# A decoder layer on eight cores: another order of TensorE's work while x arrives, one pair of banks per GLU block, halo products apart

### What is the reference?

```python
hn = rms_norm(h, pre_norm_w[l])
z = hn @ w_in[l] + b_in[l]
u_conf = z[..., 2 * D_LRU:2 * D_LRU + 2 * D_CONF]
...
v = u[..., :D_CONF] * jax.nn.sigmoid(u[..., D_CONF:])
v = causal_depthwise_conv(v, dw_w, dw_b)   # width 31
```

### What was edited?

TensorE's list while x arrives is written anew: the second tile's transposes stand ahead of the first "ua" product; the first half of GLU block 2 ("ub", then "ua", 512 columns each) stands in front of the products of the fifth and of the sixth x tile; block 2's second half comes in two pieces of 256 columns; the products of a tile for blocks 0 and 1 stand together, behind its transposes. Each of blocks 0 to 2 has one pair of banks for both of its halves and its halo product, so a second half waits for the first half's GLU, and a halo product for the second half's. The halo products, which stood together behind the own tiles, are set apart, the third behind block 3's first piece. The lists of ScalarE and VectorE are reordered to suit, tiles 9 to 16 as well. (Two helper tables further on name the semaphores that release the first banks of the next stage; they follow the new banks.)

```diff
--- before.py
+++ after.py
@@ -48,21 +48,8 @@
     return {(0, 0): 1, (1, 0): 2, (2, 0): 3, (0, 1): 4, (1, 1): 5, (2, 1): 6}[(j, h)] if j < 3 else 3 * j + h - 2
 
 
-def u_before(j, h):
-
-    if j < 2:
-        return (0, 0) if (j, h) == (1, 1) else None
-    if j == 3:
-        return (2, h)
-    return (1, h) if j == 2 else (j - 1, h)
-
-
 def u_bank(j, h):
-    if j < 2:
-        return {(0, 0): 0, (1, 0): 2, (0, 1): 4, (1, 1): 0}[(j, h)]
-    if j == 2:
-        return 0 if h == 1 else 2
-    return (2, 0, 4)[h]
...
@@ -358,8 +345,8 @@
                 e.wait_ge(S.a_tr, last + 1 + (last >= HALO))
                 e.wait_ge(S.v_tr, last + 1 + (last >= HALO))
                 h, o = i // 4, 128 * (i % 4)
-                if i == 4 and j == 1:
-                    e.wait_ge(S.a_ub if kind == "ub" else S.v_v, u_n(0, 0))
+                if i == 4:
+                    e.wait_ge(S.a_ub if kind == "ub" else S.v_v, u_n(j, 0))
                 q = win_q(kind, j)
                 win_wait(q)
                 ins = proj(q, PSB[u_bank(j, h) + (kind == "ua")][:, o:o + 128 * n].rearrange("p (q n) -> p q n", n=128),
@@ -367,22 +354,16 @@
                 if (i + n) % 4 == 0:
                     ins.then_inc(S.t_ub if kind == "ub" else S.t_ua, 1)
 
-            def ub(j, h):
-                e.wait_ge(S.a_ub, u_n(*u_before(j, h)))
-                win_wait(win_q("ub", j))
-                proj(win_q("ub", j), half(PSB[u_bank(j, h)]), own_cols(h)).then_inc(S.t_ub, 1)
-
-            def ua(j, h):
-                e.wait_ge(S.v_v, u_n(*u_before(j, h)))
-                win_wait(win_q("ua", j))
-                proj(win_q("ua", j), half(PSB[u_bank(j, h) + 1]), own_cols(h)).then_inc(S.t_ua, 1)
+            def first_half(kind, j):
+                win_wait(win_q(kind, j))
+                proj(win_q(kind, j), half(PSB[u_bank(j, 0) + (kind == "ua")]), own_cols(0)).then_inc(
+                    S.t_ub if kind == "ub" else S.t_ua, 1)
 
             def ub3(j, p):
-                if j == 3 and p == 2:
-                    e.wait_ge(S.a_ubh, 3)
-                    e.wait_ge(S.a_ub, u_n(1, 1))
+                if j == 3:
+                    e.wait_ge(S.a_ubh, p + 1)
                 else:
-                    e.wait_ge(S.a_ub, u_n(*u_before(j, p)))
+                    e.wait_ge(S.a_ub, u_n(j - 1, p))
                 if j == 3 and p == 0:
                     e.wait_ge(S.a_trh, 1)
                     e.wait_ge(S.v_trh, 1)
@@ -390,11 +371,10 @@
                 proj(win_q("ub", j), PSB[u_bank(j, p)][:, 0:352], lambda k: HNTF[:, k, 352 * p:352 * p + 352]).then_inc(S.t_ub, 1)
 
             def ua3(j, p):
-                if j == 3 and p == 2:
-                    e.wait_ge(S.v_vh, 3)
-                    e.wait_ge(S.v_v, u_n(1, 1))
+                if j == 3:
+                    e.wait_ge(S.v_vh, p + 1)
                 else:
-                    e.wait_ge(S.v_v, u_n(*u_before(j, p)))
+                    e.wait_ge(S.v_v, u_n(j - 1, p))
                 win_wait(win_q("ua", j))
                 proj(win_q("ua", j), PSB[u_bank(j, p) + 1][:, 0:352],
                      lambda k: HNTF[:, k, 352 * p:352 * p + 352]).then_inc(S.t_ua, 1)
@@ -402,16 +382,11 @@
             def halo(j):
                 e.wait_ge(S.a_tr, 9)
                 e.wait_ge(S.v_tr, 9)
-                if j > 0:
-                    e.wait_ge(S.a_ubh, j)
-                else:
-                    e.wait_ge(S.a_ub, u_n(0, 1))
-                proj(win_q("ub", j), PSB[4][:, 0:32], lambda k: HNTP[:, k, 1008:1040]).then_inc(S.t_ubh, 1)
-                if j > 0:
-                    e.wait_ge(S.v_vh, j)
-                else:
-                    e.wait_ge(S.v_v, u_n(0, 1))
-                proj(win_q("ua", j), PSB[5][:, 0:32], lambda k: HNTP[:, k, 1008:1040]).then_inc(S.t_uah, 1)
+                e.wait_ge(S.a_ub, u_n(j, 1))
+                proj(win_q("ub", j), PSB[u_bank(j, 1)][:, 0:32], lambda k: HNTP[:, k, 1008:1040]).then_inc(S.t_ubh, 1)
+                e.wait_ge(S.v_v, u_n(j, 1))
+                proj(win_q("ua", j), PSB[u_bank(j, 1) + 1][:, 0:32],
+                     lambda k: HNTP[:, k, 1008:1040]).then_inc(S.t_uah, 1)
 
 
             e.wait_ge(S.d_npre, 16)
@@ -419,41 +394,52 @@
             for b in range(4):
                 e.matmul(PSB[b], lhsT=row1[0:1, :], rhs=NROW[0:1, 512 * b:512 * b + 512], start=True,
                          stop=True).then_inc(S.t_np, 1)
+            def glu_01(i):
+                glu_part("ub", 0, i)
+                glu_part("ua", 0, i)
+                glu_part("ub", 1, i)
+                glu_part("ua", 1, i)
+
             transposes(0)
             glu_part("ub", 0, 0)
+            transposes(1)
             glu_part("ua", 0, 0)
-            transposes(1)
             glu_part("ub", 0, 1)
             glu_part("ua", 0, 1)
             glu_part("ub", 1, 0, 2)
             transposes(2)
             glu_part("ub", 0, 2)
             glu_part("ua", 0, 2)
-            transposes(3)
             glu_part("ub", 1, 2)
             glu_part("ua", 1, 0, 3)
-            for i in range(3, 8):
-                glu_part("ub", 0, i)
-                glu_part("ua", 0, i)
-                if i == 5:
-                    ub(2, 0)
-                if i < 7:
-                    transposes(i + 1 + (i == 6))
-                glu_part("ub", 1, i)
-                glu_part("ua", 1, i)
-                if i == 5:
-                    transposes(7)
-                    ua(2, 0)
+            transposes(3)
+            glu_01(3)
+            transposes(4)
+            first_half("ub", 2)
+            glu_01(4)
+            transposes(5)
+            first_half("ua", 2)
+            glu_01(5)
+            transposes(HALO)
+            transposes(7)
+            glu_part("ub", 2, 4, 2)
+            glu_part("ua", 2, 4, 2)
+            glu_01(6)
+            transposes(8)
+            glu_01(7)
+            glu_part("ub", 2, 6, 2)
+            glu_part("ua", 2, 6, 2)
             halo(0)
+            transposes(9)
             halo(1)
-            T_AT = {2: (None, 9), 3: (10, 11), 4: (12, 13), 5: (14, 15), 6: (16, None), 7: (None, None)}
-            ub(2, 1)
-            ua(2, 1)
-            transposes(9)
+            ub3(3, 0)
+            ua3(3, 0)
             halo(2)
+            T_AT = {3: (10, 11), 4: (12, 13), 5: (14, 15), 6: (16, None), 7: (None, None)}
             for j in range(3, 8):
-                ub3(j, 0)
-                ua3(j, 0)
+                if j > 3:
+                    ub3(j, 0)
+                    ua3(j, 0)
                 ub3(j, 1)
                 if T_AT[j][0] is not None:
             e.wait_ge(S.v_one, 1)
             e.activation(out=vcol("hin"), in_=vcol("one"), func=AF.Sqrt)
             squares(0)
             root(0)
...
-                squares(i)
-                if i != 2:
-                    copy_t(i - 1)
-                root(i)
+            squares(1)
+            copy_t(0)
+            root(1)
+            copy_t(1)
+            squares(2)
+            root(2)
+            copy_t(2)
+            squares(3)
+            root(3)
+            squares(4)
+            copy_t(3)
+            root(4)
             sigmoid_b(0, 0)
             sigmoid_b(1, 0)
-            squares(6)
+            squares(5)
+            copy_t(4)
+            root(5)
+            squares(HALO)
             copy_t(5)
-            root(6)
+            root(HALO)
             squares(7)
+            root(7)
+            sigmoid_b(2, 0)
+            copy_t(HALO)
+            copy_t(7)
             squares(8)
-            root(7)
-            copy_t(6)
             root(8)
-            sigmoid_b(2, 0)
-            copy_t(7)
             squares(9)
             copy_t(8)
+            root(9)
             sigmoid_b(0, 1)
             sigmoid_b(1, 1)
+            sigmoid_b(2, 1)
             sigmoid_h(0)
+            copy_t(9)
             sigmoid_h(1)
             squares(10)
-            root(9)
+            sigmoid3(3, 0)
+            sigmoid_h(2)
+            squares(11)
             root(10)
-
-            squares(11)
+            root(11)
+            sigmoid3(3, 1)
+            copy_t(10)
             squares(12)
-            sigmoid_b(2, 1)
-            copy_t(9)
-            sigmoid_h(2)
-            root(11)
+            copy_t(11)
+            sigmoid3(3, 2)
+            squares(13)
             root(12)
-            for j in (3, 4):
-                sigmoid3(j, 0)
-                sigmoid3(j, 1)
-                copy_t(10 + 2 * (j - 3))
-                squares(13 + 2 * (j - 3))
-                copy_t(11 + 2 * (j - 3))
-                sigmoid3(j, 2)
-                squares(14 + 2 * (j - 3))
-                root(13 + 2 * (j - 3))
-                root(14 + 2 * (j - 3))
+            root(13)
+            sigmoid3(4, 0)
+            sigmoid3(4, 1)
+            copy_t(12)
+            squares(14)
+            copy_t(13)
+            sigmoid3(4, 2)
+            squares(15)
+            root(14)
+            root(15)
```

(108 more changed lines are left out.)

### What did one profiled run look like?

How to read it: one execution, slowest core, us unless ns; L and a number is a source line. 1 busy time by engine, 2 the same in 40 slices (tenths; PEclk the granted TensorE clock), 3 DMA queues, 4 the chain that set the end, 5 groups by cost and what they waited for, 6 DMA issues and landing times.

```text
span 604.2 us, 11008 instructions; the slowest of 8 cores (599.4 to 604.2 us)
## 1 busy us (share of the span) xinstructions
PE 574.4 (95%) x3872; PEld 328.3 (54%) x3872; DVE 339.9 (56%) x501; ACT 295.3 (49%) x451; POOL 85.7 (14%) x129
## 2 busy tenths in 40 slices
PE   4579999899999999999999999999999999999994
PEld 1568766566665555555555556544555444444442
DVE  4266455451134496878787877848726705344443
ACT  2349474652114657575767576626994004222211
POOL 1002000000101140413223131432210000000000
PEclk9999999899999999999999999999999999999998
DMA  8999999974899454545444444299999404444551
GB/s 183 231 234 237 220 237 226 235 134 88 136 180 155 87 92 86 93 81 93 80 80 79 80 78 79 37 143 170 171 170 182 177 1 140 139 140 142 171 173 73
DMA packets 30407, 83.57 MB, mean 138 GB/s; under 512 B 11249, under 2 KB 11377, under 8 KB 26993
## 3 DMA queue, kind: packets, MB, share of 16 engines
q0 software_dynamic: 11952, 43.52, 44.1%
q1 hardware_dynamic: 18402, 39.34, 22.4%
HBM read 115.82 MB, written 10.55 MB: 209 GB/s over the span
## 4 chain that ended last, share of the span: by engine, by line
PE 85%; DMA 7%; issue 3%; DVE 2%; ACT 1%; DVEq 0%; SPq 0%; ACTq 0%; POOLq 0%
PE ps L352 49%; PE ps L652 18%; PE ps L506 5%; PE ps L643 5%; DMA xs<-xp 3%; PE ps L533 3%; DMA win<-w_in_r 2%; PE ps L337 2%; DVE hnb L945 2%; DMA xs<-xo 1%; PE ps L520 1%; PE ps L516 1%; PE ps L602 1%; PE ps L590 1%; ACT jk L682 0%
## 5 line engine op out<-in xcount | busy, mean ns | idle before, releaser
L352 PE MATMUL ps<-hnt,win 128*128 128x512 bf16 (+3 forms) x1584 | 265.0, 323 | 7.4 <-ACT hnt L695 4.5
L352 PEld LDWEIGHTS ps<-hnt,win 128*128 128x128 bf16 x1584 | 136.8, 98 | 113.4 <-issue 8.3
L901 ACT ACTIVATE jk<-ps 128x512 bf16<-128x512 f32 x32 | 19.1, 596 | 107.7 <-PE ps L652 107.4
L352 PE MATMUL ps<-hntp,win 128*128 128x346 bf16 (+2 forms) x480 | 63.1, 283 | 0.4 <-issue 0.2
L652 PE MATMUL ps<-wout,yl 128*128 128x512 bf16 x256 | 60.0, 379 | 0.0
L652 PE MATMUL ps<-wout,yc 128*128 128x512 bf16 x256 | 60.0, 379 | 0.0
L352 PEld LDWEIGHTS ps<-hntp,win 128*128 128x128 bf16 x480 | 40.1, 97 | 20.7 <-issue 0.5
L1278 DVE TENSOR_TENSOR outt<-ps,npost 128x512 f32<-128x512 f32 x32 | 22.0, 690 | 45.3 <-ACT jk L901 44.9
L1310 POOL DMA_DIRECT2D win<-w_in_r x36 | 19.2, 534 | 190.9 <-PE ps L352 113.9
L682 ACT ACTIVATE jk<-xs 128x2048 bf16<-128x2048 f32 (+1 forms) x17 | 32.4, 1907 | 24.7 <-DMA xs<-xo 14.1
L652 PEld LDWEIGHTS ps<-wout,yl 128*128 128x128 bf16 x256 | 25.0, 98 | 30.2
(11 more groups left out here) (132 smaller groups left out, 693.3 us busy)
## 6 DMA issues: line engine op xcount, KB each, us to landing
win<-w_in_r POOLq DMA_DIRECT2D x36, 512.0 KB, 8.2
dg<-taps POOLq DMA_DIRECT2D x16, 640.0 KB, 8.6
xs<-xo SPq DMA_DIRECT2D x8, 1024.0 KB, 12.2
xs<-xp SPq DMA_DIRECT2D x8, 1024.0 KB, 16.7
wout<-w_out POOLq DMA_DIRECT2D x16, 512.0 KB, 17.2
xe<-xo SPq DMA_DIRECT2D x8, 1024.0 KB, 6.4
out<-outt SPq DMA_DIRECT2D x32, 256.0 KB, 2.9
vd<-v SPq DMA_DIRECT2D x8, 264.0 KB, 10.3
```

The costliest lines, as they stand in the source:

```text
L352: ins = e.matmul(out, lhsT=WIN[win_slot(q)][:, k, :], rhs=rhs(k), start=(k == 0), stop=(k == KT - 1))
L901: e.activation(out=JK2, in_=PSB[(i % 2) * 4 + dsl], func=AF.Square, accum_out=OSQ[i][:, dsl:dsl + 1]).then_inc(S.a_osq, 1)
```

### What were the times without the change?

| | |
|---|---|
| median of 3 runs | 605.01 us (604.37 to 605.69) |
| profiled execution | 605.7 us; span of its slowest core 604.2 us |
| spans of the 8 cores | 599.4 to 604.2 us, mean granted TensorE clock 0.995 to 0.998 |
| TensorE (PE) busy | 574.4 us, 95% |
| VectorE (DVE), ScalarE (ACT), GpSimd (POOL) busy | 339.9 us, 295.3 us, 85.7 us |
| chain that ended last | PE 85%, DMA 7%, issue 3%, DVE 2%, ACT 1% |
| DMA share in the first 70 us | 80 to 90% in nearly every slice |

### Faster or slower?

The edit cost 1.3% of the run time.

The changed kernel takes 611.44 us (median of 4 runs, 610.91 to 613.14) against 604.69 us (median of 4, measured beside it): 1.0126 times as long, 95% interval 1.0111 to 1.0140, so slower by 6.8 us. In the profiled execution the spans of the eight cores are 604.6 to 611.6 us, mean 607.3; before they were 599.4 to 604.2 us, mean 601.5. Tiles are counted from 0, as in the code: the fourth tile is tile 3, the ninth is tile 8.

A forecast was written before the change was run, and what follows sets the result against it. The prediction took TensorE to bound this stage, so only its idle time and slow clock could change. Its terms, -2.5 + 1.2 + 6.6 - 3.8 = +1.5 us, gave 606.5 us, range 602.8 to 610.0.

The forecast's parts named there:

- the start: Second tile's transposes go ahead of a product waiting for weights; chain moves about 3 us, 2 to 3 won (-2.5).
- the new waits up to tile 9: TensorE waits at the fourth, ninth (about 1.4 us each) and eighth tiles (about 1), less old idle: net +1.2 us.
- the gain at tile 13: TensorE's wait of 2.1 us at 114 to 116 us and about 1.7 us of slow work after it go: -3.8.
- The tile 10 step: TensorE idles about 4.9 us for tile 10's late scale, then loses some 1.7 us at a lower clock: +6.6.

### Why was the prediction wrong?

The forecast was slower, 606.5 us within 602.8 to 610.0; measured were 611.44 us. The direction and the largest cause were right; the sum was +1.5 us where +6.8 came.

**The main cause of the outcome.** The scale of x tile 10 comes too late. On ScalarE its root stands behind the third halo product's sigmoid, tile 11's squares and a table load; on VectorE its scale stands behind GLU block 3's first piece, which needs the first store of v to have landed, and that store can only be issued after the first halo product, which the change moved back (on the slowest core the store was issued at 88.35 us instead of 76.35). TensorE has one product of 2.55 us to do in the meantime and then waits 4.5 to 6.3 us on all eight cores, mean 5.2, and runs another 1.7 us behind at the lower clock. Shown by putting the work of tiles 10 and 11 on ScalarE and VectorE ahead of these, with TensorE's new order left alone: 605.6 us, 1.0018 times the kernel before (1.0008 to 1.0028) instead of 1.0126, so six sevenths of the loss are gone. With only the store taken out of the way it was 609.4 us and the wait 4.1 us on every core; with only tile 10 moved and the store left ahead of tile 11 it was 608.7 us. So the order of the new lists of ScalarE and VectorE, behind TensorE's new order, cost most of the time; putting TensorE's order at the fourth and ninth x tile back won nothing (613.27 us).

The Trainium skill, page "PSUM — Partial Sum Buffer", section "Engine vs sequencer instructions", says that the queues of ScalarE and VectorE are strict FIFO. The trace agrees: VectorE stood 6.18 us at block 3, until 98.0 us, and the halo's GLU behind it, whose sigmoid had ended at 94.8 us, ran only after that, at 98.5. The page "ScalarE: Activation LUTs" of the Trainium skill, section "What ACT_TABLE_LOAD costs", gives 1283 ns for a table load and 1380 ns more for a drain. Here the load took 1.28 us, as the page says, but it began 0.02 us after the instruction before it and was followed by the root after 0.01 us: the trace shows no drain, and the switch cost 1.28 us.

**Step by step**, by the mean start of the transposes over the cores (tiles counted from 0, so the ninth tile is tile 8). Two terms failed, by 2.0 us each: the start with the new waits up to tile 9, and the gain at tile 13.

- *The tile 10 step: a wait of 4.9 us and 1.7 us of slow clock, +6.6.* Right. Measured 5.2 us and 1.7 us (from tile 10's to tile 11's transposes 7.5 us against 5.8), +6.9. That the store adds about 1.2 us was right too: 1.0.
- *The start: 2 to 3 us won by the second tile's earlier transposes.* Right in kind, too large: the second tile's transposes come 2.4 us earlier in the mean (23.9 to 21.5 us), but the third's only 1.7 (32.4 to 30.7 us). On the slowest core the third x tile landed at 26.6 us, and the chain could not go ahead of that.
- *The new waits up to tile 9: +1.2 net.* Too small: +2.4 in the mean (from the third tile's transposes until TensorE was ready for tile 10's, 61.6 us against 59.2). The three new waits were there as described (1.5 us behind the fourth tile's transposes, 1.0 ahead of the eighth's, 1.5 behind the ninth's), but one of 0.86 us ahead of the ninth tile's transposes was missed on all eight cores. The low clock was left out too. In this execution it hit the slowest core alone behind the transposes of the third and the ninth tile: 64 products took 8.06 us where they take 5.44 at full clock, and 96 took 8.85 instead of 7.23, so 4.2 us, or 0.5 in the mean of eight. With idle products put into TensorE's waits they ran at full clock. Start and new waits together, forecast as -1.3 us, came out at +0.7 in the mean, and on the slowest core at about +4.9 (tile 10 could have started at 97.2 us, against 92.3).
- *Tile 13: the wait ahead of its transposes and the slow clock behind it go, -3.8.* Too large. The wait and slow clock were read from the one core that the page shows. On the other seven cores that wait was 0 to 0.4 us; what they had was 0.7 to 1.6 us at tile 15. From tile 11 to tile 16 the change gave back 1.8 us in the mean, not 3.8, though the 3.8 was true for the one core. Tiles 13 and 15 before, on another core (core 0):

```profile
113.22 1.06 PE L337 MATMUL ps<-ident,hnb 128*128 128x128 bf16 x16
...
131.10 1.05 PE L337 MATMUL ps<-ident,hnb 128*128 128x128 bf16 x16 [1.62 <-DVE hntp L954]
```

The sum of what was measured is 0.7 + 5.2 + 1.7 - 1.8 = 5.8 us, as at tile 16 and in the mean span. Where the last microsecond up to 6.8 comes from is open. The traces are of one execution each, and that of the kernel before was the longest of its four (605.69 us): its mean span of 601.5 us lies above the 600.0 us that 22 executions of the same kernel, taken beside the later runs, had on average, so it may make the difference look too small. In the two profiled executions the cores' spans spread over 7.0 us instead of 4.8, but over the four executions of the changed kernel that spread was 4.3 to 7.0 us, and 5.5 on average in those 22 of the kernel before, so a wider spread is not shown. Of the 5.3 us by which the forecast's +1.5 fell short of +6.8, then, 4.0 lie in the two failed terms, 0.3 in the tile 10 step, and 1.0 is open.

### What carries over to other kernels?

When a list of an in-order engine is reordered, look at each producer of the bottleneck and add up what stands ahead of it, with table loads and the youngest DMA that anything ahead of it waits for; a small item that hangs on a store (here a GLU piece of 0.6 us) must not stand ahead of a scale that TensorE needs. Price a wait of TensorE with the low clock that may follow it. A gain read from the one core that a profile shows has to be looked for on the others, since the time is that of whichever core is slowest.

### What did the runs show of the hardware?

The clock did not follow from the length of the wait alone. With idle products put into TensorE's waits, the stretch from 88 to 110 us reads as follows on two cores:

```profile
core 2: us, PE busy (x), PEclk, DMA share, GB/s
88.00:110.00 22.00, 19.40 (x207) 0.92 1.02 258
...
core 6: us, PE busy (x), PEclk, DMA share, GB/s
88.00:110.00 22.00, 18.89 (x214) 1.00 1.01 256
```

Ahead of tile 10's transposes core 6 waited 3.11 us and kept the full 2.4 GHz; core 2 waited 2.60 us and fell to 1.2 GHz for part of the stretch. The Trainium skill, page "TensorE: Matmul & The Clock Gate", Part 1, says that throttled is the default and that activity releases it; this case agrees in the large: with the idle products five of eight cores kept 1.00 in that stretch, where without them all eight fell to 0.84 to 0.92. Cores 2 and 6 show that the same program can fall on either side.
